# Memory attention's weights turned in 32x32 blocks and by transfers, with another order at the last pairs and another last store

### What is the reference?

```python
def reference(x, mem, positions, pre_norm, post_norm, mem_norm, w_in, w_kv_mem,
              w_out, conv_w, diff_lambda, diff_subln):
    for i in range(DEPTH):
        h = _rms_norm(x, pre_norm[i])
        proj = h @ w_in[i]
        proj_tok = proj[..., : 3 * TOK_WIDTH]
        q_mem = proj[..., 3 * TOK_WIDTH: 3 * TOK_WIDTH + CROSS_WIDTH]
        gate = proj[..., 3 * TOK_WIDTH + CROSS_WIDTH:]
        if i % N_MIXERS == 0:
            tok_out = _short_conv_mixer(proj_tok, conv_w[i // N_MIXERS])
        else:
            tok_out = _diff_attention_mixer(proj_tok, positions, diff_lambda[i // N_MIXERS],
                                            diff_subln[i // N_MIXERS], i)
        mem_n = _rms_norm(mem, mem_norm[i])
        cross_out = _memory_cross_attention(q_mem, mem_n, w_kv_mem[i])
        branch = jnp.concatenate([tok_out, cross_out], axis=-1) * jax.nn.silu(gate)
        y = branch @ w_out[i]
        x = x + _rms_norm(y, post_norm[i])
    return x

def _memory_cross_attention(q_mem, mem_n, w_kv):
...
    scores = jnp.einsum('bshd,bmhd->bhsm', q, km,
                        preferred_element_type=jnp.float32) * (HEAD_DIM ** -0.5)
    probs = jax.nn.softmax(scores, axis=-1)
    o = jnp.einsum('bhsm,bmhd->bshd', probs.astype(vm.dtype), vm)
    return o.reshape(b, s, CROSS_WIDTH)
```

### Which lines change?

The 16 transposes of TensorE per layer (`cross_turn`) are gone. VectorE transposes the weights in 32x32 blocks from one half of an area to the other (`cross_blocks`, four instructions), ScalarE issues 16 transfers that bring each block row to its group of 32 partitions (`cross_move`, 64 KB each), and the split reads them from SBUF instead of PSUM; the values' matmuls read the weights in runs of 32 columns. The places of these steps in the groups move. At the last pairs the transposes of pair 4 and the values of pair 5 stand ahead of unit 2 of the group, not of units 0 and 1, the transposes of pair 5 ahead of unit 6, not 5, and two steps of VectorE come one unit earlier. At the end one of the second tile's four column parts is scaled by ScalarE, added by GpSimd and stored by ScalarE's queue.

```diff
--- before.py
+++ after.py
@@ -35,3 +35,3 @@
 
-STORES = [(0, 0, 1024), (0, 1024, 2048)] + [(1, ACOLS * g, ACOLS * (g + 1)) for g in range(4)]
+STORES = [(0, 0, 1024), (0, 1024, 2048)] + [(1, ACOLS * g, ACOLS * (g + 1)) for g in range(1, 4)]
 LAMBDA_INIT = 0.8 - 0.6 * math.exp(-0.3 * 1)
@@ -136,4 +136,6 @@
 
-    xprobT_hi, xprobT_lo = ([sb_at(f"xprobT_{part}{l}", [P, CROSS_HEADS, 2 * MEM_LEN], at + first)
+    xprobT_hi, xprobT_lo = ([sb_at(f"xprobT_{part}{l}", [P, 4, 512], at + first)
                              for l, at in enumerate((s_at, xb_at))] for part, first in (("hi", 4 * 2048), ("lo", 0)))
+    xprobT = [a[:, 0:2048].rearrange("p (a c) -> p a c", a=4) for a in (S, L1)]
+    xblocks = [a[:, 2048:4096] for a in (S, L1)]
     free = [XC[:, 12:16, :].rearrange("p k c -> p (k c)"), sb_at("cross_hi1", [P, 2048], xb_at + 4 * 4096)]
@@ -219,2 +221,3 @@
     gpost_loaded, out_stored = sem("gpost_loaded"), sem("out_stored")
+    rstd_known, first_scaled, first_added = sem("last_rstd_known"), sem("first_columns_scaled"), sem("first_columns_added")
     qrot_loaded, krot_loaded = sem("qrot_loaded"), sem("krot_loaded")
@@ -237,3 +240,4 @@
                                                    sem("xexp_done"), sem("xprob_ready"))
-    xt_done, xpt_ready, xo_done, xo_taken = sem("xturn_done"), sem("xprobT_ready"), sem("xout_done"), sem("xout_taken")
+    xblocks_turned, xblocks_moved = sem("xprob_blocks_turned"), sem("xprob_blocks_moved")
+    xpt_ready, xo_done, xo_taken = sem("xprobT_ready"), sem("xout_done"), sem("xout_taken")
     tanh_done, branch_ready = sem("tanh_done"), sem("branch_ready")
@@ -368,3 +372,3 @@
             sp.dma_start(out_v[:, t, lo_col:hi_col], xres[:, t, lo_col:hi_col]).then_inc(out_stored, 16)
-        sp.wait_ge(out_stored, 16 * len(STORES))
+        sp.wait_ge(out_stored, 16 * (len(STORES) + 1))
 
@@ -383,2 +387,5 @@
 
+        pool.wait_ge(first_scaled, 1)
+        nc.gpsimd.tensor_tensor(xres[:, 1, 0:ACOLS], y_all[:, 1, 0:ACOLS], xres[:, 1, 0:ACOLS], ALU.add)\
+          .then_inc(first_added, 1)
 
@@ -505,11 +512,2 @@
 
-        def cross_turn(l):
-            pe.wait_ge(xprob_ready, l + 1)
-            for h in range(CROSS_HEADS):
-                for m in range(MEM_LEN // P):
-                    for t in range(TT):
-                        last = nc.tensor.transpose(ps[:, 4 + h, 256 * m + P * t:256 * m + P * (t + 1)],
-                                                   xprob[l][:, 2 * h + t, P * m:P * (m + 1)], ident)
-                last.then_inc(xt_done, 1)
-
         def cross_values(l):
@@ -521,3 +519,4 @@
                     v_hi, v_lo = (v[l][:, m, P * h:P * (h + 1)] for v in (vm_hi, vm_lo))
-                    p_hi, p_lo = (p[l][:, h, 256 * m:256 * (m + 1)] for p in (xprobT_hi, xprobT_lo))
+                    p_hi, p_lo = (p[l].rearrange("p a (h t m r) -> p h m t a r", h=CROSS_HEADS, t=TT, m=2)[:, h, m]
+                                  for p in (xprobT_hi, xprobT_lo))
                     mm(o, v_lo, p_hi, start=m == 0, stop=False)
@@ -578,3 +577,2 @@
         column_group(G_XG0 + 1, U_XG0 + B_UNITS, 0, XA)
-        cross_turn(0)
 
@@ -597,3 +595,3 @@
                 G = G_MIX + 4 * j + g
-                at = {} if g else {3: lambda: branch_turn(j - 1)} if j else {4: first_cross_values}
+                at = {} if g else {3: lambda: branch_turn(j - 1)} if j else {6: first_cross_values}
                 row_group(G, U_MIX + A_UNITS * (4 * j + g), G % 2, XA, in_order, at=at)
@@ -631,5 +629,3 @@
                 cross_scores(1)
-            elif g == 1:
-                cross_turn(1)
-            else:
+            elif g == 2:
                 cross_values(1)
@@ -688,2 +684,7 @@
         done0 = MIXES + 1
+
+        def last_values():
+            diff_out_turn(PAIRS - 2, PAIRS * 8)
+            diff_values(PAIRS - 1)
+
         for g in range(4):
@@ -694,4 +695,3 @@
                                           6: done0 + PAIRS + 1, 7: done0 + PAIRS + 2}),
-                      at={0: lambda: diff_out_turn(PAIRS - 2, PAIRS * 8), 1: lambda: diff_values(PAIRS - 1),
-                          5: lambda: diff_out_turn(PAIRS - 1)} if g == 0 else {},
+                      at={2: last_values, 6: lambda: diff_out_turn(PAIRS - 1)} if g == 0 else {},
                       half_first=g == 3)
@@ -810,6 +810,12 @@
 
+        def cross_move(l):
+            act.wait_ge(xblocks_turned, 4 * (l + 1))
+            for a, b in QUADRANTS:
+                act.dma_start(xprobT[l][32 * b:32 * b + 32, a, :], xblocks[l][32 * a:32 * a + 32, 512 * b:512 * (b + 1)])\
+                   .then_inc(xblocks_moved, 16)
+
         def cross_take(l):
-            for h in range(CROSS_HEADS):
-                act.wait_ge(xt_done, 4 * l + h + 1)
-                run(xprobT_hi[l][:, h, :], ps[:, 4 + h, :], ACT.Copy).then_inc(xpt_hi, 1)
+            act.wait_ge(xblocks_moved, 256 * (l + 1))
+            for a in range(4):
+                run(xprobT_hi[l][:, a, :], xprobT[l][:, a, :], ACT.Copy).then_inc(xpt_hi, 1)
 
@@ -912,5 +918,4 @@
         column_group(G_XG0 + 1, U_XG0 + B_UNITS, 0, at={2: lambda: cross_vm_high(0)})
+        cross_move(0)
         tanh_of(G_XG0 + 1, val0, xin)
-        cross_take(0)
-
         def branch_high(j):
@@ -929,3 +934,3 @@
                 if g == 0:
-                    row_group(G, u, G % 2, x_rows, at={4: lambda: branch_high(j - 1)} if j else {})
+                    row_group(G, u, G % 2, x_rows, at={4: lambda: branch_high(j - 1)} if j else {2: lambda: cross_take(0)})
                 else:
@@ -976,7 +981,5 @@
             row_group(G_V + g, U_V + A_UNITS * g, (G_V + g) % 2, V[:, :, ACOLS * g:ACOLS * (g + 1)],
-                      at=({2: lambda: cross_queries_high(1)}, {3: lambda: cross_vm_high(1)}, {2: tables})[g])
+                      at=({2: lambda: cross_queries_high(1)}, {3: lambda: cross_vm_high(1)}, {1: lambda: cross_move(1), 2: tables, 4: lambda: cross_take(1)})[g])
             if g == 0:
                 cross_exp(1)
-            elif g == 1:
-                cross_take(1)
 
@@ -1028,2 +1031,8 @@
 
+        act.wait_ge(rstd_known, 2)
+        run(y_all[:, 1, 0:ACOLS], y_all[:, 1, 0:ACOLS], ACT.Copy, scale=y_rstd[:, 1:2]).then_inc(first_scaled, 1)
+        act.wait_ge(first_added, 1)
+        act.dma_start(out[0].rearrange("(p t) d -> p t d", p=P)[:, 1, 0:ACOLS], xres[:, 1, 0:ACOLS])\
+           .then_inc(out_stored, 16)
+
 
@@ -1239,4 +1248,4 @@
 
-            for h in range(CROSS_HEADS):
-                low_part(xprobT_lo[l][:, h, :], ps[:, 4 + h, :], xprobT_hi[l][:, h, :], xpt_hi, 4 * l + h, xpt_ready)
+            for a in range(4):
+                low_part(xprobT_lo[l][:, a, :], xprobT[l][:, a, :], xprobT_hi[l][:, a, :], xpt_hi, 4 * l + a, xpt_ready)
 
@@ -1266,2 +1275,9 @@
 
+        def cross_blocks(l):
+            dve.wait_ge(xprob_ready, l + 1)
+            for h in range(CROSS_HEADS):
+                blocks = xblocks[l].rearrange("p (b h c r) -> p h c b r", b=4, h=CROSS_HEADS, c=4)[:, h]
+                V_.transpose(blocks, xprob[l][:, 2 * h:2 * h + 2, :].rearrange("p t (m b r) -> p (t m) b r", m=2, b=4))\
+                  .then_inc(xblocks_turned, 1)
+
         column_group(G_XG0, 4, U_XG0, 1, val0, at={0: lambda: cross_queries_low(0)})
@@ -1270,5 +1286,5 @@
         cross_normalise(0)
-        column_group(G_XG0 + 1, 5, U_XG0 + B_UNITS, 0, val0, at={3: lambda: cross_vm_low(0)})
+        column_group(G_XG0 + 1, 5, U_XG0 + B_UNITS, 0, val0,
+                     at={2: lambda: cross_blocks(0), 3: lambda: cross_vm_low(0)})
         op(silu_twice(2, xin, val0, xgate[:, 2:4, :]))
-        cross_weights_low(0)
 
@@ -1315,3 +1331,4 @@
             G, u = G_MIX + 4 * j, U_MIX + 4 * A_UNITS * j
-            row_group(u, at={5: lambda: branch_low(j - 1)} if j else {6: first_cross_branch})
+            row_group(u, at={5: lambda: branch_low(j - 1)} if j else {3: lambda: cross_weights_low(0),
+                                                                               7: first_cross_branch})
 
@@ -1394,4 +1411,4 @@
             V_.memset(cols[:, 95:96], 0.0).then_inc(angle_ready, 1)
-        row_group(U_V + A_UNITS, at={3: lambda: cross_vm_low(1), 5: angles})
-        row_group(U_V + 2 * A_UNITS, at={1: lambda: cross_weights_low(1)})
+        row_group(U_V + A_UNITS, at={3: lambda: cross_vm_low(1), 5: angles, 7: lambda: cross_blocks(1)})
+        row_group(U_V + 2 * A_UNITS, at={5: lambda: cross_weights_low(1)})
 
@@ -1505,3 +1522,3 @@
         column_group(G_XG1, columns, U_XG1, G_XG1 % 2, val1,
-                     at={1: lambda: softmax_max(st, PAIRS - 1), 2: lambda: softmax_weights(st, PAIRS - 1, 1)})
+                     at={0: lambda: softmax_max(st, PAIRS - 1), 2: lambda: softmax_weights(st, PAIRS - 1, 1)})
         cross_branch(0, MIXES + PAIRS + 3)
@@ -1513,3 +1530,3 @@
                       at={1: lambda: out_take(st, PAIRS - 2, 0), 2: lambda: out_norm(st, PAIRS - 1, 1),
-                          5: lambda: out_take(st, PAIRS - 1, 1)}
```

(4 more changed lines are left out.)

### What does the profiler show before the change?

One profiled execution on the slowest core, in us unless ns is written; L12 is line 12 of the kernel. 1 busy time (PEld: TensorE's weight loads), 2 busy tenths in 40 slices (PEclk: granted clock), 3 DMA queues, 4 the chain that ended last, 5 costly groups with the idle time before them and its releaser, 6 DMA issues.

```text
span 954.3 us, 12693 instructions
## 1 busy us (share of the span) xinstructions
PE 939.1 (98%) x4784; PEld 795.1 (83%) x4784; DVE 632.1 (66%) x826; ACT 504.3 (53%) x801; POOL 1.2 (0%) x9
## 2 busy tenths in 40 slices
PE   9999999999999999999999999999999999979996
PEld 7888888888888888888888888888888888868885
DVE  5878765754665475555685567466788888876555
ACT  6767633444434434444465456437577576574442
POOL 0000000000000000000000000000000000000000
PEclk9999999999999999999999999999999999989998
DMA  9757467667766666676566645664764764744552
GB/s 333 241 162 242 150 195 210 194 195 220 209 200 187 191 197 219 221 242 240 167 226 199 194 139 194 182 213 134 220 198 141 213 197 134 241 138 155 195 198 88
DMA packets 123870, 186.35 MB, mean 195 GB/s; under 512 B 6765, under 2 KB 66477, under 8 KB 123306
## 3 DMA queue, kind: packets, MB, share of 16 engines
q1 hardware_dynamic: 122138, 178.80, 60.2%
q10 hardware_dynamic: 1680, 6.85, 2.0%
HBM read 178.82 MB, written 2.10 MB: 190 GB/s over the span
## 4 chain that ended last, share of the span: by engine, by line
PE 96%; DVE 1%; DMA 1%; issue 1%; ACT 1%; SPq 0%; POOL 0%; DVEq 0%; POOLq 0%; ACTq 0%
PE psum L410 22%; PE psum L471 19%; PE psum L472 19%; PE psum L473 19%; PE psum L411 11%; PE psum L663 1%; DMA stage_area<-in_mem_dram 1%; PE psum L490 1%; PE psum L534 0%; DVE lo_ring L1040 0%; PE psum L511 0%; PE psum L652 0%; PE psum L644 0%; PE psum L643 0%; PE psum L642 0%
## 5 line engine op out<-in xcount | busy, mean ns | idle before, releaser
L1040 DVE TENSOR_TENSOR lo_ring<-raw_ring,hi_ring 128x1024 fp32r<-128x1024 f32 x318 | 386.0, 1222 | 261.7 <-ACT hi_ring L718 261.3
L718 ACT ACTIVATE hi_ring<-raw_ring 128x1024 fp32r<-128x1024 f32 x318 | 335.6, 1062 | 374.6 <-PE psum L473 275.3
L410 PE MATMUL psum<-hT_split,hi_ring 128*128 128x512 f32 x832 | 292.7, 397 | 0.0
L411 PE MATMUL psum<-hT_split,lo_ring 128*128 128x256 f32 x832 | 232.1, 279 | 0.0
L410 PEld LDWEIGHTS psum<-hT_split,hi_ring 128*128 128x128 f32 x832 | 156.1, 188 | 37.9 <-issue 2.0
L471 PE MATMUL psum<-hi_ring,hT_split 128*128 128x512 f32 x480 | 187.1, 390 | 0.0
L472 PE MATMUL psum<-lo_ring,hT_split 128*128 128x512 f32 x480 | 186.8, 389 | 0.0
L473 PE MATMUL psum<-hi_ring,hT_split 128*128 128x512 f32 x480 | 186.8, 389 | 0.0
L411 PEld LDWEIGHTS psum<-hT_split,lo_ring 128*128 128x128 f32 x832 | 156.8, 188 | 0.1
L473 PEld LDWEIGHTS psum<-hi_ring,hT_split 128*128 128x128 f32 x480 | 90.1, 188 | 18.8
L471 PEld LDWEIGHTS psum<-hi_ring,hT_split 128*128 128x128 f32 x480 | 90.1, 188 | 18.5
(11 more groups left out here) (225 smaller groups left out, 742.3 us busy)
## 6 DMA issues: line engine op xcount, KB each, us to landing
raw_ring<-in_w_in_dram SPq DMA_DIRECT2D x224, 512.0 KB, 3.8
raw_ring<-in_w_out_dram SPq DMA_DIRECT2D x64, 512.0 KB, 4.0
raw_ring<-in_w_kv_mem_dram SPq DMA_DIRECT2D x30, 512.0 KB, 4.1
layer_area<-layer_area SPq DMA_DIRECT2D x48, 64.0 KB, 3.5
x_residual<-in_conv_w_dram ACTq DMA_DIRECT2D x3, 768.0 KB, 6.0
stage_area<-in_mem_dram SPq DMA_DIRECT2D x8, 256.0 KB, 6.5
x_residual<-in_x_dram SPq DMA_DIRECT2D x2, 1024.0 KB, 8.6
layer_area<-in_post_norm_dram ACTq DMA_DIRECT2D x2, 1024.0 KB, 5.9
```

Of the source, the lines that this page charges most:

```text
L410: mm(o, hi[:, k, P * c:P * (c + 1)], X[:, kt, :], start=kt == 0, stop=False)
L411: last = mm(o[:, SEQ:], lo[:, k, P * c:P * (c + 1)], X[:, kt, 0:SEQ], start=False, stop=kt == KT - 1)
L718: run(whi[:, slot, :], raw[:, slot, :], ACT.Copy).then_inc(hi_ready, 1)
L1040: V_.tensor_tensor(wlo[:, slot, :], raw[:, slot, :], whi[:, slot, :].bitcast(f32), SUB)\
```

### What were the times without the change?

| what | value |
|---|---|
| time, median of 3 runs | 956.06 us (955.55 to 956.22) |
| time of the profiled execution | 956.12 us |
| its span in the profile | 954.3 us |
| granted TensorE clock, mean | 0.994 |
| busy: TensorE | 939.1 us, 98% |
| busy: VectorE | 632.1 us, 66% |
| busy: ScalarE | 504.3 us, 53% |
| busy: GpSimd | 1.2 us |
| transfers | 186.35 MB, 195 GB/s |
| chain that ended last | PE 96%, DVE 1%, DMA 1%, issue 1%, ACT 1% |

### What happened to the run time?

New time over old: 1.0053, so slower.

| kernel | us, median | ratio to before, 95% interval |
|---|---|---|
| before, timed beside it | 955.80 (955.41 to 956.22) | |
| changed | 961.23 (959.46 to 961.5) | 1.0053 [1.0035, 1.0070] |

The change makes the kernel slower by 5.4 us. The profiled execution of the changed kernel is the fastest of its four, 959.46 us with a span of 957.7 us, against 956.12 us and 954.3 us before. The trace therefore shows 3.4 us of the difference; what the other executions had more has no trace.

The account below looks back on a forecast made before the run. TensorE was taken to bound the kernel almost throughout, ScalarE and VectorE work counting only beyond a lead of four ring units; costs 12.5 us minus gains 10.8 us made 1.7 us slower, 957.8 us, between 948 and 963.

Parts of the forecast that it names:

- The issues cost about what the nearest row showed, and they block ScalarE: Memory attention, each layer: 16 transfers at 0.59 us per issue, SyncE's 64 KB row, keep ScalarE from high parts for 9.4 us.
- The forecast's other way: ScalarE's issues cost 0.46 us or less, first stand about 2 us, layer 1's mostly vanish: about 949 us; chance of faster 0.36.
- The stand in layer 0: Memory attention, first layer: the next low part comes about 5 us late, plus 2.6 us for the low clock: 7.8 us cost.
- The stands in layer 1: Memory attention, second layer: issues, two table loads and late low parts cost stands of 2.1, 1.6 and 1.0 us, 4.7 us.
- What the removed transposes return: Memory attention: taking 16 transposes per layer off TensorE returns 3.3 us over both layers.
- Last pairs: TensorE's 5.06 us stand before the transposes and 2.6 us of low clock go; VectorE holds about 1 us: 6.9 us gain.
- The last store: Kernel's end: VectorE has three finishing steps of 0.68 us in place of four, a gain of 0.6 us.

### Why was the prediction right in its direction and too small in its size?

Forecast was 957.8 us (948 to 963), 1.7 us slower; measured were 961.23 us, 5.4 us slower (ratio 1.0053 [1.0035, 1.0070]). The time lies in the range, but the loss is three times the forecast one. That the sum came as near as it did is partly luck: misses of both signs met in it.

The main cause of the outcome: the turning of memory attention's weights by VectorE's block transposes and 16 transfers per layer costs 10.7 us when it is done alone (966.3 against 955.58 us), because ScalarE issues the transfers one after the other, 0.61 us each, and makes no high parts of weights in the 10.2 us that they take, so that TensorE stands 5.5 us in layer 0 and 3.0 us in layer 1 and runs at half clock behind both. With the issuing moved to GpSimd and more room between the block transposes and the values' matmuls, the changed kernel took 946.71 us; with that room but ScalarE issuing, 959.14 us. Against these 10.7 us stand the 7.1 us that the new order of the last pairs gains.

Step by step:

- **The issues cost about what the nearest row showed, and they block ScalarE: right.** The forecast took 0.59 us from SyncE's transfers of the same shape; ScalarE's took 0.61 us, 10.2 us per layer in place of 9.4. The forecast's other way, that they would cost what an issue from DRAM costs, 0.46 us, did not come true. On SyncE, too, an issue of this shape inside SBUF takes longer than a load of weights from DRAM (0.59 against 0.37 us); whether the place or the shape makes the difference, no run separates. The Trainium skill, "DMA: Bandwidth & Descriptors", section "Issuing engines are not separate DMA queues", says that issuing from several engines saves only the time of initiating a transfer, "which is usually small relative to the DMA itself". This case agrees for one transfer, 0.61 us beside 3.2 us to landing; sixteen in a row overlap in flight but not in the issuer, and moving them to GpSimd, with equal room, saved 12.4 us.
- **The stand in layer 0: right in its sum.** Forecast 7.8 us, of it 2.6 us for the low clock behind the stand; the trace has 5.7 us of stand, about 1.9 us from a mean granted clock of 0.54 (mostly the lower of the two levels, 1.2 GHz) and 0.6 us more at the first low part: 8.2 us.
- **The stands in layer 1: mis-sized.** Forecast 2.1, 1.6 and 1.0 us, 4.7 us in all, with the full clock; the trace has 3.2, 0.3 and 1.0 us, and the low clock, which I had left out here, adds about 1.6 us: 6.1 us. A stand of 3.0 us was enough for the clock to fall to 0.57, where the one stand of the kernel before with the low clock behind it had 5.06 us.
- **What the removed transposes return: mostly right.** The forecast had 3.3 us; 16 of them hold TensorE 1.66 us. In the kernel in which nothing else stands (GpSimd issuing, more room) they returned 1.1 us in layer 0 and 1.7 us in layer 1 by the lag of equal events: in layer 0 they had bridged the wait for the next low part, which now shows as 0.4 us.
- **Last pairs: right.** Forecast 6.9 us; the new order alone gained 7.1 us (948.45 against 955.58 us), and 7.8 us between the profiled spans. The stand of 5.06 us and the stretch at clock 0.56 are gone, and the clock is 1.00. Of the about 1 us for which the forecast let VectorE hold two later units, the trace of this kernel shows 0.3 us.
- **The last store: wrong in sign.** Forecast was 0.6 us of gain, since VectorE has one finishing step fewer when ScalarE scales a quarter of the last tile, GpSimd adds it and ScalarE's queue stores it; the traces show a loss of 0.5 us. I priced the three steps left at what they cost alone. Beside GpSimd's addition (952.75 to 954.48 us) the last of the three took 1.75 us in place of 0.75 and ended 0.5 us after GpSimd: three steps took 3.08 us where four had taken 2.74. This agrees with the Trainium skill, "SBUF — State Buffer", section "SBUF: two separate sides": VectorE and GpSimd share a pair of ports, and for operations like these whoever starts first has it for the whole instruction while "the other fully blocks". In timed runs of the new order with and without the new store (948.99 against 948.45 us) the 0.5 us is not resolved; it stands on the traces.

The three parts taken one by one give 10.7 - 7.1 + 0.5 = 4.1 us, inside the interval of the measured 5.4 us (3.3 to 6.7 us). By the trace of the changed kernel the misses are 0.4 us in layer 0, 1.4 us in layer 1 and 1.1 us at the last store, and the other way 0.8 us at the last pairs and 0.3 us ahead of layer 0; they lead from the forecast 1.7 us to the 3.4 us between the profiled executions, within 0.1 us. What the timed runs have beyond that stays open: three of the four executions of the changed kernel ran 1.7 to 2.0 us longer than the one that was profiled, and no trace shows where.

What I had not forecast at all is the second limit. With GpSimd issuing and nothing else changed the kernel took 958.42 us: in layer 0 TensorE then stood 6.5 us for the turned weights themselves, since from the block transposes to the split weights it takes 19.5 us and TensorE comes for them 13.2 us after. In the changed kernel the stand behind ScalarE's issues, 5.5 us, had held TensorE back by nearly the same time.

### What carries over to other kernels?

Count the issuing of transfers as work of the engine that issues them, in a row, and hold it against that engine's lead: with sixteen issues of 0.61 us and a wait ahead of them ScalarE made nothing for the ring for 13.2 us, against a lead of four units of 2.72 us, while the same transfers from an idle engine, with room for their latency, cost no time here. Before work is moved off the bounding engine, measure the whole latency of the way round, from the last producer to the consumer, against the time the program leaves; when one stall is removed, look for the one it hid. And when a stand is priced, count with the low clock behind it, also for a stand of 3 us.

### What did the runs show of the hardware that I had not expected?

- One transfer of 64 KB between groups of 32 partitions costs its issuer 0.61 us on ScalarE and 0.50 us on GpSimd (16 in 7.99 us); loads from DRAM on ScalarE cost 0.33 to 0.47 us. GpSimd was thus not the slower issuer, but to landing its transfers took 4.6 us in the median, ScalarE's 3.2 us.
- Four block transposes of 128x512 took 2.49 us, 0.62 us each, with the strided order of blocks on the output.
- The values' matmuls that read the weights in runs of 32 columns started 0.12 us apart, as with contiguous columns before.
- The granted clock fell to 0.57 behind a stand of TensorE of 3.0 us. The length alone did not decide it: in the kernel with more room and ScalarE issuing it fell behind 2.03 us (0.65 over the next 3.9 us), and with GpSimd issuing and no more room it stayed at 1.00 behind 2.32 us.
